# A decoder layer on eight cores: first pieces loaded as fp32 and cast on chip, k and v tracked by piece, cast of x1 queued later

### What does this kernel compute?

```python
h = x @ W_in + b_in                 # q | k | v | z (u, v) | gate_a | gate_g ; D = 1024, columns 5632
y_a = SWA_GQA(q, k, v, sinks)       # 16 heads on 4 kv heads of 64, window 128, blocks of 128
u, v = split(gelu(z));  v = layer_norm(v)
y_g = u * (tril(W_s) @ v + b_s)     # per chunk of 128 positions and group of 128 channels
mix = sigmoid(gate_a) * (y_a @ W_branch_attn) + sigmoid(gate_g) * (y_g @ W_branch_gmlp)
x = layer_norm(alpha * x + mix @ W_out)
x = layer_norm(alpha * x + square(relu(x @ W_up)) @ W_down)
```

### What does the change do?

The x pieces of the first half and the pieces of the first weight slot go through the SyncE queue as fp32 into `reg1`, unused at that time; DVE casts x and ACT casts the weights into their old places. The biases `bcol` and `bzv` follow in the same queue, where `bzv` had waited for the third step of the zv products. The other eight pieces stay on the GpSimd queue, those of the second weight slot after the second cast of DVE. The single buffers of `kdT` and `Vaug` become many, one for each head, part and half of the partitions, and one for each block; of the four copies of a k product, ACT makes both of the first head and DVE both of the second, where each engine made one of either head. The attention units wait for the pieces they read. The bf16 cast of x1 becomes a function of its own, `o_K`, and in the first loop is queued one unit later, behind the gate's tanh.

```diff
+        stage = [(reg1[:, i * 1024:(i + 1) * 1024], Buf("stage%d" % i)) for i in range(8)]
+        for kp in range(4):
+            k0, k1 = 2 * kp, 2 * kp + 2
+            for i, src in ((0, xT_v[:, k0:k1, 128:640]), (1, w_in_v[:, k0:k1, 2560:3072])):
+                sg_, bsg = stage[2 * kp + i]
+                ld(sg_.rearrange("p (k n) -> p k n", k=2), src, [bsg])
+        ld(bcol[:], bcol_d[:, :], [C["bcol"]])
+        ld(bzv, bzv_d[:, :], [B_bzv])
+        casts = []
+        for kp in range(4):
+            k0, k1 = 2 * kp, 2 * kp + 2
+            casts.append(cp(xT[:, k0:k1, 128:640], stage[2 * kp][0].rearrange("p (k n) -> p k n", k=2), [stage[2 * kp][1]], [B_x[0][kp]]))
+            act(ring[0][:, k0 * 512:k1 * 512], stage[2 * kp + 1][0], AF.Copy, [stage[2 * kp + 1][1]], [B_ring[0][kp]])
...
-                 writes=[B_ring[s][kp]], dma=True)
-        for kp in range(4):
-            first_x(0, kp)
-            first_w(0, kp)
+                 writes=[B_ring[s][kp]], dma=True).deps.add(casts[1])
...
-                o = zv_half(0, 0, range(2, 3), False)
-                ld(bzv, bzv_d[:, :], [B_bzv], [o])
+                zv_half(0, 0, range(2, 3), False)
...
-            B_kd = Buf("kd")
-            B_V = Buf("V")
-            Prog.alias_after([B_kd, B_V], [B_bzv])
+            B_kd = [[Buf("kd") for _ in range(6)] for _ in range(4)]
+            B_V = [Buf("V") for _ in range(NB + 2)]
+            B_kv = [b_ for row in B_kd for b_ in row] + B_V
+            Prog.alias_after(B_kv, [B_bzv])
...
-                        act(kdT[pr, hk, t0:t0 + n], ps[pr, b, 0:n], AF.Identity, [B_ps[b], C["bcol"]], [B_kd], bias=bcol[pr, 48 + hk:49 + hk])
-                        ts(kdT[po, hk, t0:t0 + n], ps[pr, b, 0:n], bcol[pr, 48 + hk:49 + hk], ALU.add, [B_ps[b], C["bcol"]], [B_kd])
+                        for i, pd in enumerate((pr, po)):
+                            if half == 0:
+                                act(kdT[pd, hk, t0:t0 + n], ps[pr, b, 0:n], AF.Identity, [B_ps[b], C["bcol"]], [B_kd[hk][ip + 3 * i]], bias=bcol[pr, 48 + hk:49 + hk])
+                            else:
+                                ts(kdT[pd, hk, t0:t0 + n], ps[pr, b, 0:n], bcol[pr, 48 + hk:49 + hk], ALU.add, [B_ps[b], C["bcol"]], [B_kd[hk][ip + 3 * i]])
...
-                   [B_ps[b], C["brow"]], [B_V])
+                   [B_ps[b], C["brow"]], B_V[b0:b0 + nb_])
...
-                P.op("pe", f, reads=[B_q[2 * hk][th], B_q[2 * hk + 1][th], B_kd], writes=[B_ps[0], B_ps[1]])
+                P.op("pe", f, reads=[B_q[2 * hk][th], B_q[2 * hk + 1][th]] + B_kd[hk], writes=[B_ps[0], B_ps[1]])
...
-                P.op("pe", f, reads=c["bpts"] + [B_V], writes=[B_ps[4]])
+                P.op("pe", f, reads=c["bpts"] + [B_V[blk], B_V[blk + 1], B_V[NB + 1]], writes=[B_ps[4]])
...
+            def o_K(blk):
                 xb, bxb = h1(6 + rot("xb", 3))
                 act(xb.bitcast(BF16), x1[:, blk, :], AF.Copy, [B_x1[blk]], bxb)
...
                 gate_unit("ga", e_, 1)
+                if 2 <= e_ < 6:
+                    o_K(e_ - 2)
                 branch_unit("ga", e_, 1)
...
                     o_B(t - 1)
+                    o_K(t - 1)
```

More of the change, by code:

```diff
@@ L411, in load_x @@
                  writes=B_x[part], dma=True, ndma=1, chan=B_x[part][0])
-        ld(bcol[:], bcol_d[:, :], [C["bcol"]])
         B_bzv = Buf("bzv")
@@ L513, in group @@
             B_sg = [Buf("sg0"), Buf("sg1")]
-            if prev is not None:
+            if prev is None:
+                for b in range(NB):
+                    Prog.alias_after([B_vln[b]] + B_uT[b], [b_ for _, b_ in stage])
+            else:
                 for b in range(NB):
@@ L630, in group @@
                         spatial(e_ - 4, th)
-            B_kd = Buf("kd")
-            B_V = Buf("V")
-            Prog.alias_after([B_kd, B_V], [B_bzv])
+            B_kd = [[Buf("kd") for _ in range(6)] for _ in range(4)]
+            B_V = [Buf("V") for _ in range(NB + 2)]
+            B_kv = [b_ for row in B_kd for b_ in row] + B_V
+            Prog.alias_after(B_kv, [B_bzv])
             wkv, bkv = w8((g, "kv", 0))
             for c_ in range(2):
-                for part, t0, n in (("h", 0, 128), (0, 128, 512), (1, 640, 512)):
+                for ip, (part, t0, n) in enumerate((("h", 0, 128), (0, 128, 512), (1, 640, 512))):
                     b = bank()
@@ L650, in group @@
                             spatial(e_, th)
-            P.op("pool", lambda e: e.memset(Vaug[:, :, :, 64:65], 1.0), writes=[B_V])
+            P.op("pool", lambda e: e.memset(Vaug[:, :, :, 64:65], 1.0), writes=[B_V[NB + 1]])
             for b0 in (0, 1, 3, 5, 7):
@@ L873, in group @@
             B_xr = [Buf("xr%d" % i) for i in range(3)]
-            Prog.alias_after(B_xr, [B_kd, B_V])
+            Prog.alias_after(B_xr, B_kv)
             B_x1 = [Buf("x1_%d" % b) for b in range(NB)]
```

### What did one profiled run look like?

The page is one execution under the profiler, slowest core; times in us unless marked ns, Lnnn a source line. Parts: engine busy times, 40 slices in busy tenths (PEclk is TensorE's granted clock), DMA queues, the critical chain, the costliest instruction groups (busy, mean ns, idle before and its releaser), DMA issues.

```text
span 1124.2 us, 16913 instructions; the slowest of 8 cores (1121.3 to 1124.2 us)
## 1 busy us (share of the span) xinstructions
PE 1032.8 (92%) x5894; PEld 503.6 (45%) x6002; DVE 617.9 (55%) x1084; ACT 354.3 (32%) x476; POOL 145.6 (13%) x170
## 2 busy tenths in 40 slices
PE   6986999999988999999999879999998989999996
PEld 2344455554434444444444544555543434444442
DVE  0876366764756421344787645677556653123377
ACT  0332476651132410231013227666313142003200
POOL 5220002000122000101223000200011111010012
PEclk9998999999999999999999989999998989999999
DMA  9996309441677870883169930572446368139012
GB/s 140 172 182 80 38 1 114 58 57 57 129 113 118 148 103 1 121 129 51 78 151 141 118 38 1 63 90 39 94 74 114 57 113 126 25 47 163 16 57 94
DMA packets 90515, 98.65 MB, mean 88 GB/s; under 512 B 4672, under 2 KB 76992, under 8 KB 89920
## 3 DMA queue, kind: packets, MB, share of 16 engines
q0 software_dynamic: 83520, 73.93, 48.8%
q1 hardware_dynamic: 6912, 23.63, 6.1%
HBM read 163.09 MB, written 8.39 MB: 153 GB/s over the span
## 4 chain that ended last, share of the span: by engine, by line
PE 69%; DVE 15%; issue 8%; ACT 5%; DMA 2%; DVEq 1%; POOL 0%; ACTq 0%; POOLq 0%; SPq 0%
PE ps L342 43%; PE ps L1006 19%; DVE scr L317 4%; ACT scr L326 3%; DVE scr L762 3%; PE ps L556 2%; DVE reg L317 2%; DVE lst L491 2%; PE ps L788 1%; DVE regK L322 1%; PE ps L663 1%; ACT regK L326 1%; PE ps L754 1%; DMA ring<-w_in 1%; PE ps L806 1%
## 5 line engine op out<-in xcount | busy, mean ns | idle before, releaser
L342 PE MATMUL ps<-reg,ring 128*128 128x512 bf16 x1494 | 345.2, 382 | 4.6 <-ACT reg L326 1.8
L342 PE MATMUL ps<-xT_s,ring 128*128 128x512 bf16 (+1 forms) x1085 | 253.6, 379 | 5.2 <-DVE regK L322 2.5
L342 PEld LDWEIGHTS ps<-reg,ring 128*128 128x128 bf16 x1536 | 148.3, 99 | 182.7 <-issue 15.1
L1006 PE MATMUL ps<-ring,reg 128*128 128x512 bf16 x1004 | 220.6, 379 | 1.1
L326 ACT ACTIVATE scr<-ps 128x512 f32<-128x512 f32 (+1 forms) x192 | 139.8, 736 | 240.0 <-PE ps L342 227.7
L342 PEld LDWEIGHTS ps<-xT_s,ring 128*128 128x128 bf16 x1120 | 104.2, 99 | 124.6 <-issue 16.8
L317 DVE SCALAR_TENSOR_TENSOR reg<-ps,scr 128x512 bf16<-128x512 f32 x128 | 87.4, 691 | 124.3 <-ACT scr L326 124.0
L1006 PEld LDWEIGHTS ps<-ring,reg 128*128 128x128 bf16 x1024 | 100.2, 98 | 120.8
L495 POOL TENSOR_TENSOR lst<-lst,mhalf 128x1 f32<-128x1 f32 x48 | 57.8, 1203 | 359.1 <-DVE lst L322 353.7
L762 DVE CUSTOM_DVE_ANT_1 scr<-ps,masks 128x1024 f32<-128x1024 f32 x64 | 78.0, 1219 | 35.6 <-PE ps L754 22.6
L326 ACT ACTIVATE scr<-scr,amx 128x1024 bf16<-128x1024 f32 x64 | 73.5, 1148 | 70.7 <-DVE amx L317 69.5
(11 more groups left out here) (67 smaller groups left out, 690.2 us busy)
## 6 DMA issues: line engine op xcount, KB each, us to landing
ring<-w_up POOLq DMA_DIRECT2D x16, 1024.0 KB, 12.3
ring<-w_down POOLq DMA_DIRECT2D x16, 1024.0 KB, 16.5
ring<-w_in POOLq DMA_DIRECT2D x12, 1024.0 KB, 30.2
ring<-w_in POOLq DMA_DIRECT2D x16, 512.0 KB, 11.8
regK<-x SPq DMA_DIRECT2D x16, 512.0 KB, 5.9
y<-scr SPq DMA_DIRECT2D x15, 512.0 KB, 2.7
ring<-w_brg POOLq DMA_DIRECT2D x8, 512.0 KB, 15.7
lnbuf<-lnrep SPq DMA_DIRECT2D x4, 1024.0 KB, 11.3
```

The lines of the kernel that those rows point to most:

```text
L342: r = e.matmul(out, lhsT=a, rhs=b, start=(k == 0), stop=(k == 7))
L1006: r = e.matmul(ps[:, b2 + half, :], lhsT=hreg[fi // 8][:, th, fi % 8, bb * 128:(bb + 1) * 128], rhs=wd[quarter][:, fi % 4, half * 512:(hal ...
```

### How long did it take before?

| what | value |
|---|---|
| time, median of 3 runs | 1126.18 us (1124.77 to 1280.58) |
| profiled execution | 1125.77 us, span 1124.2 us |
| TensorE (PE) busy | 1032.8 us, 92% of the span |
| VectorE (DVE), ScalarE (ACT) busy | 617.9 us, 354.3 us |
| chain that ended last | PE 69%, DVE 15%, issue 8%, ACT 5% |
| casting queue (GpSimd): bytes, share of 16 engines' span | 73.93 MB, 48.8% |
| uncast queue (SyncE): bytes, share | 23.63 MB, 6.1% |
| PE waits for scr of DVE L317, in L663 and L612 | 2.1 us, 1.9 us |
| PE waits for regK of DVE L322, in L342 | 2.5 us |
| idle PE in 100 to 110 us, granted clock | 4.4 us, 0.84 |

### What was expected?

The prediction took TensorE to bound the kernel at 92% of the span, with about 91 us idle. Its terms, 6 + 16 + 2 = 24 us, took 1126 to 1102 us, range 1093 to 1113.

### Did it help?

Change in run time: -2.6%.

The changed kernel takes 1095.77 us (median of 4 runs, 1094.58 to 1096.28) against 1125.82 us for the kernel before in the same set of runs: the ratio is 0.9735 with a 95% interval of 0.9716 to 0.9754, some 30 us. Some runs took 14 to 15% longer, with a lower granted clock on the cores of one die; the ratios, and the times with single buffers further down, are of the other runs alone. TensorE does the same work in 13 us less and is idle 17 us less.

The account below looks back on a forecast made before the run.

Parts of the forecast that it names:

- The start: First zv products: eight uncast 0.5 MB pieces take about 12 us instead of 15.5, bzv comes early; 6 us saved.
- k and v: k and v stage: copies into kdT run side by side on both engines, bringing back 16 of TensorE's 19 us.
- The later cast: Cast of x1: tanh no longer waits behind it, but most transpose waits hang on DVE's layer norm; 2 us saved.

### Why the prediction came out right, though its terms did not

The prediction was 1102 us with a range of 1093 to 1113, faster by over 2%; the kernel took 1095.8 us, a ratio of 0.9735. The main cause is the end of two false orders: copies of k that had waited for each other across two engines, and a tanh that had stood behind a cast it had nothing to do with. Put back alone, the single buffers for k and v cost 15 us and the old place of the cast 13 us, added up 28 of the 30 us. The sum of 24 us came out because two of its three terms erred in opposite directions; that was luck, and only the largest term was right for the reason given.

- **The start, 6 us forecast, nothing measured.** The failed step is that the eight pieces of 0.5 MB loaded without a cast (four of x, four of weights) would take 12 us instead of 15.5, at 345 GB/s, so that the first stage, the v half of z, would end near 40 us. That rate was the uncast queue's bytes over its time on the engines during the whole span, where the bytes are those of other transfers, such as loads of x for the residual and stores of y. At the start the uncast pieces moved at 240 and 269 GB/s (4 to 8 and 8 to 12 us), and the casting ones before at 127 to 151 GB/s of bf16 (4 to 16 us), which is 254 to 302 GB/s of fp32 read. The first piece landed 5.8 us after its issue (1.07 to 6.86 us) and the last at 22.0 us. So the fourth pair of x and weights was no earlier (23.3 us against 21.2 in the profiled cores), and some 100 of the 128 products of this stage still lay behind it. The bias bzv no longer held up the second half of the stage, yet that half ended near 48 us as before. With the old start put back into the changed kernel it took 1096.0 us, the same. With the other loads held back until the fp32 pieces were almost through, the last piece landed at 19.8 us and the stage ended no earlier (one run, 1094.4 us).
- **k and v, 16 us forecast, about 15 by removal, 18 to 19 by the moments of the traces.** The mechanism was right: four copies of about 0.7 us in a line for a product of 1.7, while TensorE waits for the bank. Between the first spatial product and q the two groups of tokens took 43.4 and 43.9 us in the profiled cores, and take 33.3 and 34.8. In the first group TensorE's waits fell from 9.2 to 3.0 us, and the 64 products of v between and behind them went from 10.6 to 7.3 us: the granted clock of the stage was 0.92 and is 1.00. On the mean of the eight cores these products went from 10.5 to 7.7 us. With `kdT` and `Vaug` tracked by piece but each engine copying one half of either head, as before, the kernel took 1096.6 us; with each engine copying a head of its own but single buffers 1110.3 to 1111.8. So it is the dependency: who copies what saves 2.7 us of stage time while the buffers are single, and nothing that can be measured once they are not. On the share by heads, the Trainium skill ("PSUM — Partial Sum Buffer", section "PSUM bank collisions raise a hardware error") says that two engines may not access one bank in the same 32 partitions at once, while other partitions of the bank are free to the second engine; no run here shows a collision. It makes the new share a way to drop the order between ACT and DVE within a bank, and the runs show that this order, if only DVE waits, costs nothing that can be measured.
- **The later cast, 2 us forecast, 13 measured.** The failed step is that most of the 19.6 us that the transposes of x1 wait for its cast "hang on DVE's layer norm", so that freeing the tanh behind the cast would give little. The cast did wait for the layer norm (7.69 us idle ahead of one), but ACT runs its list in program order, so the next gate's tanh, its product long done, stood behind the cast, and DVE's next unit waited for that tanh. A unit is the work for one block of 128 tokens. DVE's work of 7.4 us (294.96 to 302.38), a cast and a tanh so closed a loop of 9.3 us a unit, where TensorE needs 7.4. Over the units TensorE ran ahead, until it stopped for 4.74 us, and the eight products behind that stop took 3.58 us instead of 1.89. With the tanh ahead of the cast the loop is broken and the unit takes 7.4 us; with the cast put back alone the kernel took 1109.1 us, the unit 9.3 us again. Of the 10.7 us that the transposes still wait, 9.5 lie in the second loop (blocks 4 to 7 of a group, beside the first products of the MLP), where the cast stayed right behind its layer norm; whether it can be moved there was not tried. The Trainium skill ("PSUM — Partial Sum Buffer", section "Engine vs sequencer instructions") says that the queue of ScalarE is strictly first in, first out; the traces agree, with a tanh that began 5.5 us after its product had ended in the old order (288.6 to 294.2 us) and 0.1 us after it in the new one (288.3 to 288.4 us).

### What carries over to other kernels?

Draw the loop before sizing a wait: if engine A waits at the head of its queue for B, and B's next work waits for something behind that head, the unit takes the sum of both, and the price is what each unit of the loop takes too long, added up, not the wait that one row shows. Here the four casts of a group came 9.3, 9.3 and 7.2 us apart and come 7.4, 7.3 and 4.0 us apart, which is 7.2 us in all. Track a tile by the pieces that are read, since one name for a whole tile serialises writers that touch different parts of it. Take a transfer's rate from the same stretch and the same kind of transfer, and ask how much work lies behind the last piece before counting an earlier first piece as gain.

### What did the runs show of the hardware that was not expected?

- Loads from memory with a cast to bf16 and loads of fp32 without one read equally fast with all eight cores loading: over 4 to 16 us 254 to 302 GB/s of fp32 for the casting loads of the kernel before, and 238 to 313 GB/s for the uncast ones where the casting loads were held back until 19.2 us. The cast in the DMA cost no rate here.
- A stop of TensorE cost more than itself. After 4.74 us idle, eight products of 512 columns took 3.58 us, 0.45 us each, against 1.89 us in a row without the stop; the granted clock over 313 to 318 us was 0.66, so that most of them ran at the lower level of 1.2 GHz. Over both groups and all eight cores of the kernel before, the eight products behind the stop of 4.5 to 4.7 us took 2.9 to 3.6 us. In the two stages of group 0 such slower products made 3.3 us of the 10.0 and 1.7 us of the 7.2 us gained on the profiled cores.
- Behind a short wait the clock is not the same on every core. In the changed kernel the 32 products of v behind a wait of 1.2 us took 3.65 us on ten and 5.2 to 5.3 us on six of the sixteen occasions (two groups, eight cores); where it was 5.3 us on core 7, the granted clock over 100 to 107 us was 0.76. One core's rows do not give the price of such a wait.
